# Plain fp32 products in every projection of a hybrid decoder step, and the merge adds on GpSimd

## The chip, the cores and the metric

The kernel runs on one core of one Trainium2 chip. The metric is the device time of one execution in microseconds (us). TensorE (PE) multiplies, VectorE (DVE) and GpSimd (POOL) do elementwise work, ScalarE (ACT) does activations and copies, and SyncE (SP) issues the DMA transfers. Only PE writes PSUM here, and ACT and DVE read it.

## What is computed

One layer of a hybrid decoder for a prompt of 1024 tokens and 8 single decode tokens (1032 columns in all), in fp32:

```
h      = rms_norm(x) * norm_w
proj   = h @ w_in + b_in            # 1024 x 10248; split into four branches, their gates, merge gates
out_a  = gated delta rule, out_b = RG-LRU, out_c = forgetting attention, out_m = attention into 256 memory tokens
up_n   = out_n @ w_branch[n]        # four products, 512 -> 1024
merged = sum_n sigmoid(mgate_n) * up_n
y      = x + merged @ w_out         # 1024 -> 1024
```

The memory tokens are projected too: `rms_norm(mem) @ w_mem_kv`, 1024 x 1024 for 256 tokens.

## The kernel before

**Tiles and products.** All weights of the projections are cut into 120 tiles of 128 output channels: 80 of `w_in` (8 blocks k of 128 input channels each), 8 of `w_mem_kv` (8 blocks), and 32 of `w_branch` (4 blocks). They are used in a fixed order in time, tile t from buffer `t % 2`. `project_step(t, k)` (L272) issues the matmuls of one tile and one block: the activations are streamed as three groups of 344 columns (256 columns for the memory tokens) against the tile's 128x128 block. A step for `w_in` tiles is issued 640 times, for `w_branch` 128 times, for memory tiles 64 times.

**Products in three passes.** Each operand is kept as two rounded halves of type fp32r, high and low. For each step the kernel issues three matmuls per group: high weight by high activation, high weight by low activation, low weight by high activation (L276 to L279), so nine matmuls in a step of three groups. ACT makes the high half of each weight tile (`split_hi`, L245) and GpSimd the low half (`split_lo`, L254); the memory tiles' low halves come from DVE. The splits are put by hand into the programs of ACT and GpSimd, between other work, and PE waits at k = 0 of each tile for `w_lo`. The load of tile t on SP's queue waits for the low half of tile t-2. Activations are split in the same way: `hH, hL` in `setup` (ACT then DVE), the memory tokens, each branch output in `BranchIn` (a product on DVE, a copy on ACT, a subtraction on DVE), and the merged output in `merge_and_output`, where the factor 0.5 is put in as well.

**Stages.** Setup; 12 tiles for the delta rule's q, k and v with their convolution; 4 gate tiles; 8 memory tiles; the delta rule, with 18 merge gate tiles put between its steps; fk, fv, fq; the forgetting attention with 10 more gate tiles in between; the merges of branches 2 and 0; RG-LRU; the merge of branch 1; mq; the memory attention with 4 tiles in between; the merge of branch 3 and the output projection. PE's order of work is written out by hand, and each engine runs its own program, tied to the others by semaphores. Small products (attention, delta rule, the RG-LRU blocks at L2208) are plain fp32 matmuls already.

**Merge.** `Merge` (L1034) projects the 8 tiles of a branch. For each, DVE computes (gate + 1) * PSUM into a slot of `m_th` (three slots), which also empties the PSUM banks, and then, except for the first branch merged, adds the slot to `merged` (L1127). The add tells `summed`, for which the reload of the slot waits. In `merge_and_output` (L1188) ACT and DVE then make `hH` and `hL` of each merged tile, `w_out` is split by ACT and GpSimd, and `part` (L1302) streams 512 columns of `w_out` against 128 tokens, three matmuls for each of 8 blocks in each of 18 units (u = output half, token tile). DVE adds x to each unit and SP stores it. Units 0 and 1 run their blocks k = 0 to 6 before either takes k = 7.

**Ends of stages.** At three places `joined` (L175) ends with a barrier of all engines (L194).

Of the kernel before, what the change touches and what calls it, by code (L numbers as in the profile page):

```python
# [17 lines left out]
F32R = mybir.dt.float32r  # L18
# [6 lines left out]
P = 128  # L25
# [7 lines left out]
H = 4  # L33
# [12 lines left out]
RSQRT_SEED = float(0x5F3759DF)  # L46

# [77 lines left out]
class Kernel:  # L125


    def __init__(self, nc, ins, outs, ctx):
# [3 lines left out]
        self.hH, self.hL = sb("hH", [P, KD, TOK], F32R), sb("hL", [P, KD, TOK], F32R)  # L132
        self.raw = sb("w_raw", [P, 2, KD, P])
        self.wH, self.wL = sb("wH", [P, 2, KD, P], F32R), sb("wL", [P, 2, KD, P], F32R)
# [14 lines left out]
        at = nc.sbuf_base  # L149
        self.OT = sb("branch_in", [P, H, TOK])  # L150
        self.OT_r = self.rounded("branch_in_r", at)
        self.dn_convs = self.dn_space.enter_context(nc.sbuf_tensor("dn_conv_states", [P, 12, 24], F32))

        self.w_loaded = [sem("w_loaded0"), sem("w_loaded1")]
        self.w_hi, self.w_lo = sem("w_hi"), sem("w_lo")
# [3 lines left out]
        self.at_load = self.at_hi = self.at_lo = 0  # L159
# [37 lines left out]
    def rounded(self, name, at):  # L197

        return self.nc.alloc_sbuf_tensor_at(name, [P, H, TOK], F32R, offset=at)

    @contextmanager
    def gate_buffer(self, name):

        at = self.nc.sbuf_base
        with self.nc.sbuf_tensor(name, [P, H, TOK], F32) as G:
            yield G, self.rounded(name + "_r", at)

# [37 lines left out]
    def split_hi(self, act, upto):  # L245
        for t in range(self.at_hi, min(upto, len(self.tiles))):
            nk = self.tiles[t][1]
            act.wait_ge(self.w_loaded[t % 2], 16 * (t // 2 + 1))
            if t >= 2:
                act.wait_ge(self.tile_done, t - 1)  # L250
            act.activation(self.wH[:, t % 2, 0:nk], self.raw[:, t % 2, 0:nk], ACT.Identity).then_inc(self.w_hi, 1)  # L251
            self.at_hi = t + 1

    def split_lo(self, pool, upto):  # L254
        for t in range(self.at_lo, min(upto, len(self.tiles))):
            nk = self.tiles[t][1]
            pool.wait_ge(self.w_hi, t + 1)
            pool.tensor_tensor(self.wL[:, t % 2, 0:nk], self.raw[:, t % 2, 0:nk],  # L258
                               self.wH[:, t % 2, 0:nk].bitcast(F32), ALU.subtract).then_inc(self.w_lo, 1)
            self.at_lo = t + 1  # L260
# [11 lines left out]
    def project_step(self, pe, t, xH, xL, k, groups=3, cols=G3):  # L272

        _, nk, _, b = self.tiles[t]
        if k == 0:
            pe.wait_ge(self.w_lo, t + 1)  # L276
            before = [u for u in range(t) if self.tiles[u][3] == b]
            if before:
                pe.wait_ge(*self.emptied(before[-1]))  # L279
        for n, (w, x) in enumerate(((self.wH, xH), (self.wH, xL), (self.wL, xH))):  # L280
            for g in range(groups):
                last = pe.matmul(self.ps[:, b + g, 0:cols], w[:, t % 2, k], x[:, k, g * cols:(g + 1) * cols],  # L282
                                 start=(k == 0 and n == 0), stop=(k == nk - 1 and n == 2))
        if k == nk - 1:
            last.then_inc(self.tile_done, 1)

    def project(self, pe, t, xH, xL, groups=3, cols=G3, meanwhile=None, ahead=None):

        for k in range(self.tiles[t][1]):
            if ahead:  # L290
                ahead(k)
            self.project_step(pe, t, xH, xL, k, groups, cols)
            if meanwhile:
                meanwhile(k)


def setup(K):
# [3 lines left out]
    LOWS = [(0, 0), (0, 1)] + [x for k in range(6) for x in ((1, k), (0, k + 2))] + [(1, 6), (1, 7)]  # L301
# [3 lines left out]
    for x, part in enumerate(TURNS):  # L305
        BANK[part] = 3 + x if x < 5 else BANK[LOWS[x - 5]]
    with ExitStack() as c:
# [4 lines left out]
        NW, HS = sb("norm_cols", [P, KD]), sb("h_sample", [P, KD, NB])  # L312
# [8 lines left out]
        xT, hi, lo = K.sem("x_transposed"), K.sem("h_hi"), K.sem("h_lo")  # L321
        sample, sampleT = K.sem("h_sample_steps"), K.sem("h_sample_turned")
# [22 lines left out]
        cols = lambda g: slice(512 * g, 512 * g + 512)  # L345
        HSP = K.ps[:, 0, 0:KD * NB]

        @block.sync
        def _(sp):
# [6 lines left out]
            K.loads(sp, 1)  # L356
            for dst, src in par_dmas:
                sp.dma_start(dst, src).then_inc(par_in, 16)
            K.loads(sp, 2)
# [5 lines left out]
        def _(pool):  # L365
# [5 lines left out]
            K.split_lo(pool, 2)  # L371

        @block.scalar
        def _(act):
            a = K.A(act)

            def high(x):
                g, k = TURNS[x]
                act.wait_ge(xT, x + 1)
                act.activation(K.hH[:, k, cols(g)], psum(g, k), ACT.Identity, scale=NW[:, k:k + 1]).then_inc(hi, 1)  # L380
# [7 lines left out]
            K.split_hi(act, 1)  # L388
            act.wait_ge(nw_in, 16)
            high(0)  # L390
            high(1)
# [3 lines left out]
            for x in range(2, 5):  # L395
                high(x)
            act.wait_ge(sample, 1)
            act.activation(K.hH[:, :, SEQ:TOK], HS[:], ACT.Identity).then_inc(sample, 1)
            for x in range(5, 10):
                high(x)  # L400
            K.split_hi(act, 2)
            for x in range(10, len(TURNS)):
                high(x)
# [11 lines left out]
        def _(dve):  # L415
# [11 lines left out]
            def low(g, k):  # L427
                dve.wait_ge(hi, TURNS.index((g, k)) + 1)
                dve.scalar_tensor_tensor(K.hL[:, k, cols(g)], psum(g, k), NW[:, k:k + 1],
                                         K.hH[:, k, cols(g)].bitcast(F32), ALU.mult, ALU.subtract).then_inc(lo, 1)  # L430
# [11 lines left out]
            for x, part in enumerate(LOWS):  # L442
                low(*part)
                if x == 0:
                    dve.wait_ge(sampleT, 1)
                    dve.tensor_tensor(HS[:], HSP.rearrange("p (k b) -> p k b", b=NB),
                                      NW[:].unsqueeze(2).broadcast_to([P, KD, NB]), ALU.mult).then_inc(sample, 1)
                if x == 1:
                    dve.wait_ge(sample, 2)
                    dve.tensor_tensor(K.hL[:, :, SEQ:TOK], HS[:], K.hH[:, :, SEQ:TOK].bitcast(F32), ALU.subtract  # L450
                                      ).then_inc(sample, 1)

        def turn(pe, x):
            g, k = TURNS[x]
            if x >= 5:
                pe.wait_ge(lo, x - 4)
# [30 lines left out]
        def left(eng):  # L487
            eng.wait_ge(lo, 2 * KD)
            eng.wait_ge(tab, 4)
            eng.wait_ge(sample, 3)  # L490

        def ready(pe, k):

            if k == 0:
                pe.wait_ge(sample, 3)
            for x in range(7 + 2 * k, min(9 + 2 * k, len(TURNS))):
                turn(pe, x)
            if k == KD - 1:
                pe.wait_ge(lo, 2 * KD)
                tables(pe)  # L500
            pe.wait_ge(lo, LOWS.index((1, k)) + 1)
# [4 lines left out]
class SmallColumns:  # L506
# [7 lines left out]
    def __init__(self, K, sb):  # L514
        M = self.M
        self.K = K
        self.W, self.WH, self.WL = sb("sw", [P, KD, M]), sb("swH", [P, KD, M], F32R), sb("swL", [P, KD, M], F32R)
# [9 lines left out]
                  ("loaded", "prep", "split", "done", "z", "t1", "u", "val", "beta", "tr", "cum", "moved", "rowT",  # L527
# [51 lines left out]
    def act_split(self, act):  # L579
# [2696 lines left out]
```

## Time and profile before

| | |
|---|---|
| median of three runs | 1780.56 us (1778.57 to 1784.09) |
| profiled execution | 1779.63 us, of it 1777.9 us span |
| granted TensorE clock, mean | 0.983 of 2.4 GHz |
| PE busy, weight loads busy | 95%, 90% of the span |
| DVE, ACT, POOL busy | 44%, 30%, 29% |
| DMA | 163.21 MB, 92 GB/s, one busy queue |

The span is the time from the first to the last recorded instruction; 1.7 us lie around it. A busy PE counts the time in which at least one matmul is in its pipeline. Two matmuls one behind the other overlap in the records, so a matmul's duration is longer than what it adds; what one adds is seen from the starts of neighbours, or from a long uniform stretch divided by its count.

### The profile page before, as it was taken

The page shows a single profiled execution, that of the slowest core. Times are in us where ns is not written, and L with a number is a line of the kernel's source. Part 1 is how long each engine was busy: PE and PEld are TensorE (multiplying, and loading weights), DVE is VectorE, ACT ScalarE, POOL GpSimd, SP SyncE. Part 2 cuts the span into 40 slices and gives each one's busy share as a digit, 9 for nine tenths or more (in the row PEclk, how much of TensorE's full clock was granted, in tenths as well). Part 3 has the DMA queues.
Part 4 walks back from the last instruction along what each step waited for, and adds up shares of the span by engine and source line. Part 5 has one row for each costly group of instructions (what it writes and reads, how often), then busy time and mean ns, then how long its engine had stood idle before and what let it go on. Part 6 is the DMA issues. An engine that isn't in the chain of part 4 may idle for free. (4 is left out here: it accounts for less than half of the span.)

```text
span 1777.9 us, 26816 instructions
## 1 busy us (share of the span) xinstructions
PE 1683.3 (95%) x11027; PEld 1609.0 (90%) x11027; DVE 787.0 (44%) x1199; ACT 533.3 (30%) x895; POOL 512.5 (29%) x388
## 2 busy tenths in 40 slices
PE   5999998999999998899999999999999989999999
PEld 5899998999999998899889898999989988899976
DVE  5485742333333334550365511145657540744711
ACT  6223333222222222132234323221145212554300
POOL 1343325333344314511344431212211121012310
PEclk9999999999999999899999999999999999999999
DMA  4211144222222115423255341234310332433531
GB/s 135 49 39 48 48 131 134 66 66 66 54 66 66 48 48 160 142 72 92 88 165 154 104 146 66 90 96 154 84 47 14 108 96 66 142 98 114 159 94 54
DMA packets 189367, 163.21 MB, mean 92 GB/s; under 512 B 18381, under 2 KB 157056, under 8 KB 188727
## 3 DMA queue, kind: packets, MB, share of 16 engines
q1 hardware_dynamic: 189246, 161.51, 31.0%
q8 instruction: 88, 1.44, 0.3%
q14 instruction: 33, 0.26, 0.0%
HBM read 131.38 MB, written 30.22 MB: 91 GB/s over the span
## 5 line engine op out<-in xcount | busy, mean ns | idle before, releaser
L258 POOL TENSOR_TENSOR wL<-w_raw,wH 128x1024 fp32r<-128x1024 f32 (+1 forms) x114 | 247.4, 2170 | 887.6 <-ACT wH L251 887.6
L282 PE MATMUL ps<-hH,wH 128*128 128x344 f32 x1920 | 449.3, 343 | 27.0 <-POOL wL L258 11.0
L282 PE MATMUL ps<-hL,wH 128*128 128x344 f32 x1920 | 412.2, 323 | 0.0
L282 PE MATMUL ps<-hH,wL 128*128 128x344 f32 x1920 | 409.8, 322 | 0.0
L282 PEld LDWEIGHTS ps<-hH,wH 128*128 128x128 f32 x1920 | 315.1, 192 | 40.5 <-issue 23.6
L282 PEld LDWEIGHTS ps<-hL,wH 128*128 128x128 f32 x1920 | 328.3, 191 | 0.0
L282 PEld LDWEIGHTS ps<-hH,wL 128*128 128x128 f32 x1920 | 325.3, 190 | 0.0
L251 ACT ACTIVATE wH<-w_raw 128x1024 fp32r<-128x1024 f32 (+1 forms) x120 | 112.7, 939 | 124.4 <-PE ps L282 99.3
L2743 POOL TENSOR_SCALAR fa_logits<-fox_c_bc,token_scalars 128x128 f32<-128x128 f32 (+7 forms) x32 | 58.2, 1820 | 67.5 <-PE ps L2768 50.1
L2886 DVE SCALAR_TENSOR_TENSOR fa_logits<-ps,fox_rq,fa_logits 128x512 f32<-128x512 f32 (+3 forms) x48 | 28.2, 612 | 106.5 <-POOL fa_logits L2744 59.6
L1730 ACT ACTIVATE d_m<-ps 128x512 f32<-128x512 f32 x48 | 28.6, 595 | 142.3 <-PE ps L1906 142.3
L282 PE MATMUL ps<-branch_in_r,wH 128*128 128x344 f32 x288 | 61.1, 320 | 0.0
L1122 DVE SCALAR_TENSOR_TENSOR m_th<-m_th,ps 128x1032 f32<-128x1032 f32 x24 | 29.5, 1228 | 62.5 <-PE ps L282 57.6
L1803 DVE COPY_PREDICATED d_x<-dn_lo,ps 128x512 f32<-128x512 int8 x40 | 29.6, 741 | 56.2 <-PE ps L1923 56.0
L1906 PE MATMUL ps<-d_x,d_nu 128*128 128x128 f32 x384 | 51.2, 276 | 1.5 <-DVE d_x L1803 1.5
L1906 PEld LDWEIGHTS ps<-d_x,d_nu 128*128 128x128 f32 x384 | 48.4, 191 | 3.1 <-DVE d_x L1803 3.1
L2998 ACT ACTIVATE fa_pT<-ps 128x512 f32<-128x512 f32 (+3 forms) x48 | 23.4, 488 | 89.9 <-PE ps L2768 89.9
L1809 DVE COPY d_y<-ps 128x512 f32<-128x512 f32 x40 | 27.6, 690 | 51.2 <-PE ps L1912 51.2
L1298 DVE TENSOR_TENSOR m_th<-ps,m_th 128x512 f32<-128x512 f32 (+1 forms) x18 | 12.4, 691 | 83.5 <-PE ps L1309 83.5
L282 PEld LDWEIGHTS ps<-branch_in_r,wH 128*128 128x128 f32 x288 | 48.6, 188 | 0.0
L2759 PE MATMUL ps<-merged 128*128 128x512 f32 (+3 forms) x96 | 38.1, 507 | 7.6 <-DVE fa_logits L2886 7.5
L1127 DVE TENSOR_TENSOR merged<-merged,m_th 128x1032 f32<-128x1032 f32 x24 | 42.8, 1782 | 0.8
(558 smaller groups left out, 2815.2 us busy)
## 6 DMA issues: line engine op xcount, KB each, us to landing
w_raw<-in_w_in SPq DMA_DIRECT2D x80, 512.0 KB, 5.3
m_th<-gate_spill SPq DMA_DIRECT2D x28, 516.0 KB, 4.3
gate_spill<-d_gate SPq DMA_DIRECT2D x18, 516.0 KB, 3.0
fa_kv<-in_cache_fox_k SPq DMA_DIRECT2D x32, 256.0 KB, 3.1
fa_kv<-in_cache_fox_v SPq DMA_DIRECT2D x32, 256.0 KB, 3.1
w_raw<-in_w_branch SPq DMA_DIRECT2D x32, 256.0 KB, 2.9
gate_spill<-fa_gate SPq DMA_DIRECT2D x10, 516.0 KB
x_rows<-in_x_prompt SPq DMA_DIRECT2D x8, 512.0 KB, 6.5
```

What stands on the lines that cost most here:

```text
L251: act.activation(self.wH[:, t % 2, 0:nk], self.raw[:, t % 2, 0:nk], ACT.Identity).then_inc(self.w_hi, 1)
L258: pool.tensor_tensor(self.wL[:, t % 2, 0:nk], self.raw[:, t % 2, 0:nk], self.wH[:, t % 2, 0:nk].bitcast(F32), ALU.subtract).then_inc(self. ...
L282: last = pe.matmul(self.ps[:, b + g, 0:cols], w[:, t % 2, k], x[:, k, g * cols:(g + 1) * cols], start=(k == 0 and n == 0), stop=(k == nk - ...
L1122: dve.scalar_tensor_tensor(o.rearrange("p (a b) -> p a b", a=3), TH[:, d % NT].rearrange("p (a b) -> p a b", a=3), 1.0, K.psum(t), ALU.add ...
L1127: dve.tensor_tensor(K.merged[:, d], K.merged[:, d], o, ALU.add).then_inc(self.summed, 1)
L1730: act.activation(M1[:], BM, ACT.Identity).then_inc(S["m1e"], 1)
L1803: dve.copy_predicated(X[:], mb(LO[:, l]), BX).then_inc(S["upx"], 1)
L1809: dve.tensor_copy(Y[:], BY).then_inc(S["upy"], 1)
L1906: last = pe.matmul(BM[:, h], NU[:, ch % 2, h], X[:, h], start=True, stop=True)
L2743: g.do(pool.tensor_scalar(lg, C[:, 0:w], K.TK[:, t, 1, h:h + 1], None, ALU.subtract))
L2759: pe.matmul(K.ps[:, 3 + x % 2, 0:w], Q(h, slice(t * P, (t + 1) * P)), KT[:, h, a:a + w], start=True, stop=True).then_inc(N["s"], 1)
L2886: ins = dve.scalar_tensor_tensor(lg[:, a:a + m], K.ps[:, 3 + x % 2, 0:m], rq, lg[:, a:a + m], ALU.mult, ALU.subtract)
```

## The change

Every projection becomes one plain fp32 matmul per group and block where there were three of halves. All splits go (114 on GpSimd, 120 on ACT and 4 on DVE for the weight tiles, those of the activations and of `w_out`). The weight buffers, now of one copy, become a ring of 6 slots, and SP loads two tiles further ahead. In `setup` ACT and DVE take turns at making `h`. `BranchIn` writes its product into the gate's buffer and nothing else. The add into `merged` goes from DVE to GpSimd. `merge_and_output` reads `merged` directly, loads `w_out` as two transfers of 2 MB, and puts the factor 0.5 into the last DVE step.

```diff
+SLOTS = 6
+AHEAD = SLOTS - 4
...
-    def loads(self, sp, upto):
+    def load_tiles(self, sp, upto):
         for t in range(self.at_load, min(upto, len(self.tiles))):
             src, nk = self.tiles[t][0:2]
-            if t >= 2:
-                sp.wait_ge(self.w_lo, t - 1)
-            sp.dma_start(self.raw[:, t % 2, 0:nk], src).then_inc(self.w_loaded[t % 2], 16)
+            if t >= SLOTS:
+                sp.wait_ge(self.tile_done, t - SLOTS + 1)
+            sp.dma_start(self.w[:, t % SLOTS, 0:nk], src).then_inc(self.w_loaded[t % SLOTS], 16)
...
+    def loads(self, sp, upto):
+        self.load_tiles(sp, upto + AHEAD)
...
         if k == 0:
-            pe.wait_ge(self.w_lo, t + 1)
+            pe.wait_ge(self.w_loaded[t % SLOTS], 16 * (t // SLOTS + 1))
...
-        for n, (w, x) in enumerate(((self.wH, xH), (self.wH, xL), (self.wL, xH))):
-            for g in range(groups):
-                last = pe.matmul(self.ps[:, b + g, 0:cols], w[:, t % 2, k], x[:, k, g * cols:(g + 1) * cols],
-                                 start=(k == 0 and n == 0), stop=(k == nk - 1 and n == 2))
+        for g in range(groups):
+            last = pe.matmul(self.ps[:, b + g, 0:cols], self.w[:, t % SLOTS, k], x[:, k, g * cols:(g + 1) * cols],
+                             start=(k == 0), stop=(k == nk - 1))
...
-        dve.tensor_tensor(self.SRC[:, j], self.G[:, j], self.SRC[:, j], ALU.mult).then_inc(self.prod, 1)
+        dve.tensor_tensor(self.G[:, j], self.G[:, j], self.SRC[:, j], ALU.mult).then_inc(self.prod, 1)
...
+    def pool(self, pool):
+        K, TH = self.K, self.TH
+        if self.first:
+            return
+        self.before(pool)
         for d in range(KD):
+            pool.wait_ge(*K.emptied(self.branch[d]))
+            pool.tensor_tensor(K.merged[:, d], K.merged[:, d], TH[:, d % self.NT], ALU.add
+                               ).then_inc(self.summed, 1)
...
-            if not self.first:
-                dve.wait_ge(*K.emptied(t))
-                dve.tensor_tensor(K.merged[:, d], K.merged[:, d], o, ALU.add).then_inc(self.summed, 1)
...
-                m.sync(sp, lambda sp, d: weights(d) if d < 4 else None)
-                sp.wait_ge(K.tile_done, m.end)
-                weights(4)
+                m.sync(sp, lambda sp, d: weights(d - 1) if d in (1, 2) else None)
...
-                    passes = [(k, x, w) for k in ks for x, w in ((K.hH, WH), (K.hL, WH), (K.hH, WL))]
-                    for q, (k, x, w) in enumerate(passes):
-                        if u == 0 and q % 3 == 0:
-                            pe.wait_ge(lo, k + 1)
-                        last = pe.matmul(K.ps[0:n, bank(u)], x[:, k, t * P:t * P + n], w[e][:, k],
-                                         start=(begin and q == 0), stop=(end and q == len(passes) - 1))
+                    for k in ks:
+                        if u == 0:
+                            pe.wait_ge(m.summed, k + 1)
+                        last = pe.matmul(K.ps[0:n, bank(u)], K.merged[:, k, t * P:t * P + n], W[:, k, cols(e)],
+                                         start=(begin and k == ks[0]), stop=(end and k == ks[-1]))
```

How PE's work moves is seen at the passage from the last branch's tiles to the output projection. Before, PE's rows there read (`b_m_gate_r` and `branch_in_r` are the halves of the branch output, `o_wH` and `o_wL` those of `w_out`, `hH` and `hL` those of the merged output):

```order
L282 MATMUL ps<-b_m_gate_r,wH 128x344 x3
L282 MATMUL ps<-branch_in_r,wH 128x344 x3
L282 MATMUL ps<-b_m_gate_r,wL 128x344 x3
L1309 MATMUL ps<-o_wH,hH 128x512
L1309 MATMUL ps<-o_wH,hL 128x512
L1309 MATMUL ps<-o_wL,hH 128x512
```

Now, from the gate tile of this branch to the end of the output projection, they read (`b_m_gate` is the branch output, `o_w` is `w_out`):

```order
L255 MATMUL ps<-h,w 128x344 x24
L255 MATMUL ps<-b_m_gate,w 128x344 x96
L1193 MATMUL ps<-o_w,merged 128x512 x64
L1193 MATMUL ps<-o_w,merged 8x512 x8
L1193 MATMUL ps<-o_w,merged 128x512 x64
L1193 MATMUL ps<-o_w,merged 8x512 x8
```

One matmul of the program stands where three stood, at the same places between PE's other work.

On GpSimd, from the end of branch 0's merge through RG-LRU to the end of branch 1's merge, the rows were (L258 the weight splits, L2167 and L728 fills for RG-LRU):

```order
L258 TENSOR_TENSOR wL<-w_raw,wH 128x512 x7
L258 TENSOR_TENSOR wL<-w_raw,wH 128x1024
L721 UNCONDITIONAL_BRANCH
L2167 MEMSET l_blocks 128x1024
L728 MEMSET cb_in 128x2x3
L258 TENSOR_TENSOR wL<-w_raw,wH 128x1024 x5
L948 UNCONDITIONAL_BRANCH
L258 TENSOR_TENSOR wL<-w_raw,wH 128x1024 x3
L1158 UNCONDITIONAL_BRANCH
L258 TENSOR_TENSOR wL<-w_raw,wH 128x1024
L258 TENSOR_TENSOR wL<-w_raw,wH 128x512 x8
```

and now they are (L1040 the adds):

```order
L1040 TENSOR_TENSOR merged<-merged,m_th 128x1032 x8
L684 UNCONDITIONAL_BRANCH
L2037 MEMSET l_blocks 128x1024
L691 MEMSET cb_in 128x2x3
L1090 UNCONDITIONAL_BRANCH
L1040 TENSOR_TENSOR merged<-merged,m_th 128x1032 x8
L175 UNCONDITIONAL_BRANCH
```

The splits have left GpSimd, and the eight adds of each of three merges have come to it from DVE, where each stood behind its L1122.

## Rows read from the trace of the kernel before

**Rows 1.** The page: busy time of each engine, and the granted clock in 40 slices.
```profile
PE 1683.3 (95%) x11027; PEld 1609.0 (90%) x11027; DVE 787.0 (44%) x1199; ACT 533.3 (30%) x895; POOL 512.5 (29%) x388
PEclk9999999999999999899999999999999999999999
```

**Rows 2.** Busy time by stretch: us, (x instructions), clock, DMA share, GB/s.
```profile
1170.00:1300.00 130.00, 130.00 (x818) 129.66 (x817) 68.49 (x72) 21.11 (x27) 31.22 (x22) 0.99 0.37 110
700.00:760.00 60.00, 48.37 (x281) 47.35 (x281) 36.67 (x56) 11.86 (x14) 35.68 (x25) 0.89 0.37 111
860.00:1130.00 270.00, 256.09 (x1699) 237.22 (x1700) 109.10 (x174) 92.01 (x208) 96.63 (x70) 0.98 0.43 128
```

**Rows 3.** What PE waited for: us in total, times, longest us.
```profile
PE ps L458 <- DVE x_rows L425: 16.1, 1, 16.1
PE ps L282 <- POOL wL L258: 12.7, 5, 5.5
PE ps L282 <- PEq L194: 7.7, 2, 4.4
PE ps L2759 <- DVE fa_logits L2886: 7.5, 4, 3.8
PE ps L2326 <- ACT merged L2336: 4.9, 1, 4.9
PE ps L282 <- ACT d_gate L1714: 4.6, 9, 1.3
PE ps L282 <- DVE wL L258: 3.6, 1, 3.6
PE ps L282 <- DVE c_low L1031: 2.3, 1, 2.3
```

**Rows 4.** Groups of matmuls by shape: xcount, busy us, mean ns, idle before.
```profile
L282 PE MATMUL ps<-hH,wH 128*128 128x344 f32 x1920 | 449.3, 343 | 27.0 <-POOL wL L258 11.0 <-PEq L194 7.7 <-ACT d_gate L1714 4.6
L282 PE MATMUL ps<-branch_in_r,wH 128*128 128x344 f32 x288 | 61.1, 320 | 0.0
L643 PE MATMUL ps<-hH,swH 128*12 128x344 f32 x24 | 5.1, 320 | 0.0
L2208 PE MATMUL ps<-branch_in,l_blocks 128*128 128x344 f32 x48 | 15.9, 454 | 2.0 <-ACT l_a L2236 2.0
```

**Rows 5.** Timeline of PE, plain and split products: start us, us, x records.
```profile
1309.96 1.32 PE L2208 MATMUL ps<-branch_in,l_blocks 128*128 128x344 f32 x4
1310.86 0.90 PE L282 MATMUL ps<-hH,wH 128*128 128x344 f32 x3
1312.52 1.32 PE L2208 MATMUL ps<-branch_in,l_blocks 128*128 128x344 f32 x4
```

**Rows 6.** Timeline of PE, products of 512 and of 256 columns.
```profile
907.70 0.59 PE L2759 MATMUL ps<-merged 128*128 128x512 f32 x1
930.77 1.02 PE L2759 MATMUL ps<-merged 128*128 128x512 f32 x2
264.39 0.28 PE L282 MATMUL ps<-memH,wL 128*128 128x256 f32 x1
264.51 0.28 PE L282 MATMUL ps<-memH,wH 128*128 128x256 f32 x1
```

**Rows 7.** The chain that ended last, its last long piece.
```profile
1673.85 100.08 PE ps L1309 x432
```

**Rows 8.** Splits on GpSimd and adds on DVE: groups by shape, then timeline.
```profile
L258 POOL TENSOR_TENSOR wL<-w_raw,wH 128x1024 fp32r<-128x1024 f32 x82 | 205.5, 2506 | 705.6 <-ACT wH L251 705.5
L1127 DVE TENSOR_TENSOR merged<-merged,m_th 128x1032 f32<-128x1032 f32 x24 | 42.8, 1782 | 0.8
1433.51 2.41 POOL L258 TENSOR_TENSOR wL<-w_raw,wH 128x1024 fp32r<-128x1024 f32 x1 [4.83 <-ACT wH L251]
1433.65 3.36 DVE L1127 TENSOR_TENSOR merged<-merged,m_th 128x1032 f32<-128x1032 f32 x1
1439.33 1.23 DVE L1127 TENSOR_TENSOR merged<-merged,m_th 128x1032 f32<-128x1032 f32 x1
```

More of the change, by code:

```diff
@@ L345, in setup, with made_upto @@
         cols = lambda g: slice(512 * g, 512 * g + 512)
+        def made_upto(eng, x):
+            for q in range(2):
+                if x >= q:
+                    eng.wait_ge(h_by[q], (x - q) // 2 + 1)
         HSP = K.ps[:, 0, 0:KD * NB]
@@ L394, in _ @@
                 act.activation(X[0:n, t], X[0:n, t], ACT.Identity, scale=RS[0:n, t:t + 1]).then_inc(by_act, 1)
[L395 to L403, printed above, removed]
+            for x in range(2, len(TURNS), 2):
+                weighted(x)
             act.wait_ge(tabT, 1)
@@ L441, in _ @@
             dve.wait_ge(nw_in, 16)
[L442 to L451, printed above, removed]
+            weighted(1)
+            dve.wait_ge(sampleT, 1)
+            dve.tensor_tensor(K.h[:, :, SEQ:TOK], HSP.rearrange("p (k b) -> p k b", b=NB),
+                              NW[:].unsqueeze(2).broadcast_to([P, KD, NB]), ALU.mult).then_inc(sample, 1)
+            for x in range(3, len(TURNS), 2):
+                weighted(x)
         def turn(pe, x):
@@ L638, in pe_logits @@
         K, N = self.K, self.N
-        pe.wait_ge(N["split"], 3)
+        pe.wait_ge(N["loaded"], 16 * 8)
         for k in range(KD):
-            for n, (w, x) in enumerate(((self.WH, K.hH), (self.WH, K.hL), (self.WL, K.hH))):
-                for g in range(3):
-                    last = pe.matmul(K.ps[0:self.M, 3 + g, 0:G3], w[:, k], x[:, k, g * G3:(g + 1) * G3],
-                                     start=(k == 0 and n == 0), stop=(k == KD - 1 and n == 2))
+            for g in range(3):
+                last = pe.matmul(K.ps[0:self.M, 3 + g, 0:G3], self.W[:, k], K.h[:, k, g * G3:(g + 1) * G3],
+                                 start=(k == 0), stop=(k == KD - 1))
         last.then_inc(N["done"], 1)
@@ L713, in _ @@
                 if small:
+                    K.loads(sp, t0 + 3)
                     small.sync_loads(sp)
@@ L902, in pe_last, with gate_branch @@
     def pe_last(self, pe): pass
-def gate_branch(K, t0, name, G, tag, side=None, spill=None, fetch=None, fresh=False,
-                next_by_dve=False):
+def gate_branch(K, t0, name, G, tag, side=None, spill=None, fetch=None, fresh=False):
     nc = K.nc
@@ L1077, in sync, with act @@
             self.late.late_sync(sp)
-    def pool(self, pool, upto):
-        self.K.split_lo(pool, upto)
-    def act(self, act, upto, each=None):
+    def act(self, act):
         K, t0 = self.K, self.t0
-        K.split_hi(act, t0 + 2)
         self.before(act)
-        if not self.prepared:
-            for j in range(H):
-                self.br.act_hi(act, j)
         for x, d in enumerate(self.here):
@@ L1156, in _ @@
                 m.sync(sp)
+            @block.scalar
+            def _(act):
+                m.act(act)
             @block.gpsimd
             def _(pool):
-                m.pool(pool, m.end + 1)
-            @block.scalar
-            def _(act):
-                m.act(act, m.end + 1)
+                m.pool(pool)
             @block.vector
@@ L1233, in _ @@
                     load(u)
-                for e in range(5, KD):
-                    weights(e)
                 for u, (e, t) in enumerate(units):
@@ L1611, in late_left @@
                 eng.wait_ge(S["unit"], 1)
[L1613 to L1614 removed]
+        project_tiles(K, t_kv, 8, None, units.KV, "mk", x=units.MN, cols=MEM,
+                      fresh=(units.N["out"], 32), first=(units.Y["made"], KD), late=FirstChunk(),
                       stores=[(K.emptied(t_kv + e), K.d_mkv[e], units.KV[:, e]) for e in range(8)])
@@ L2410, in _ @@
                         side.pool_part(pool, j)
-                if not by_dve:
-                    K.split_lo(pool, end + 1 if preload else end)
             @block.scalar
@@ L2457, in meanwhile @@
                             norms(pe, j - 1, range((k - 2) * TT8 // 6, (k - 1) * TT8 // 6))
-                    K.project(pe, t0 + j, xH, xL, groups=3 if row is not None else 1,
+                    K.project(pe, t0 + j, x, groups=3 if row is not None else 1,
                               cols=G3 if row is not None else cols, meanwhile=meanwhile)
```

312 lines of the change are left out of this document (92 added, 220 removed).

## The prediction

> **What bounds the kernel now.** I read the page first. PE has a matmul in flight for 1683.3 of 1777.9 us, weight loads are busy 90% of the span, and no other engine is above 44%; the granted clock is at its upper level (2.4 GHz) in nearly every slice [rows 1]. The table by stretch then says that this is so in the stages too: from 1170 to 1300 us, where PE does nothing but projection products, it is busy for 130.00 of 130.00 us, and in the forgetting attention (860 to 1130 us) still for 256.09 of 270; only a few places such as 700 to 760 us have holes, and there the clock falls to 0.89 on the mean [rows 2]. The list of waits says what the holes are: 94.6 us of idle PE in all (1777.9 - 1683.3), the largest being the wait for the first rows of x (16.1 us, setup) and the waits for low halves of weights (12.7 us by GpSimd, 3.6 us by DVE) [rows 3]. So time goes by what PE's stream costs, and work of ACT, DVE and GpSimd counts only where it is in rows 3.
>
> **What one product costs, before and after.** Split products first. In the uniform stretch 818 matmuls of 344 columns take 130.00 us [rows 2], which is 158.9 ns for one and 477 ns for three. The durations of some 320 ns [rows 4] overlap and are not what one costs.
>
> Plain products are in the trace as well, with the very same shape: the RG-LRU blocks, L2208. The program has 24 of them and the profile 48 records [rows 4], so one plain product is two records. Four records standing in a row last 1.32 us from the first start to the last end, and one lasts 0.454 [rows 4, 5]; the three distances between starts are then (1.32 - 0.454) / 3 = 0.289 us each. The check is the period: 1312.52 - 1309.96 = 2.56 us for four such records and one split step of nine matmuls [rows 5], and 4 x 0.289 + 9 x 0.1575 = 2.57. (The start at 1310.86, right behind the fourth plain record, is a matmul that is recorded as begun while it waits in the pipe.) One plain product is thus 0.578 us against 0.477 us: fewer instructions, but 0.101 us dearer for each group and block, 0.303 us for a step of three groups.
>
> Of weight loads the rows show that a plain record has one, as a split record has, and takes 0.289 us where the split one takes 0.159 [rows 2, 4, 5]: the loads are beside the streaming and not what paces it. The change takes away a third of the loads of the projections. The Trainium skill's "Perfetto Trace Analysis", section Identifying the Most-Contended Engine, tells one to judge TensorE's headroom by the busy share of weight loads and not of matmuls; read with the 90% of [rows 1] it would make this change look like a large gain, where the row on plain records makes it a loss. What the time would be if loads did pace PE is worked out as the third rival below, from rows alone.
>
> **The sum over PE.** Projection steps of three groups: 640 + 128 = 768. 768 x 0.303 = +233 us. The small columns of the delta rule (L643, 24 records of each kind [rows 4], 8 steps): +2.4 us. Memory tokens: two split matmuls of 256 columns start 0.12 us apart [rows 6], three are 0.36; plain, 256 columns scaled from 0.578 us for 344 are 0.43; 64 x 0.07 = +4.5 us. Output projection: 432 matmuls take 100.08 us [rows 7], 0.695 us for three; a plain product of 512 columns is two records that start 1.02 - 0.59 = 0.43 us apart [rows 6], 0.86 us; 18 units x 8 blocks = 144, 144 x 0.165 = +23.8 us. Together +264 us on PE. The bounds of this term are narrow: with 0.470 us for three split matmuls (the check above) it would be +280, with 0.286 us for a plain record +250.
>
> **What comes back.** Waits of PE that name a split: 12.7 + 3.6 us for weights, 2.3 for the low half of branch 2's output [rows 3]. All these go: the loads land in a few us and are now held in six slots. That is 18.6 us. The idle time in the records leaves out the first part of each wait, in which the last matmul drains, and around such holes the clock is granted at its lower level (1.2 GHz) for a while: 0.89 on the mean over the 60 us from 700 to 760 us [rows 2] is some 13 us at the lower level, in part with work in them. For drains and clock together I take 6 us. Then waits in which splits stood in the way of others: GpSimd prepares the bias tiles of the forgetting attention between splits of 2.5 us each [rows 8], and PE waits 7.5 us for DVE's logits behind it; ACT's 4.9 us before L2326 stand behind the delta rule's decode work, which shares GpSimd with the splits [rows 3]. Also each bulk step between two steps of a chain is now 0.3 us longer and hides more of the chain. I take 8 of these 12.4 us. Together 18.6 + 6 + 8 = 33 us back. The bounds: nothing back, if every hole is filled by another wait, and 60 us back, if of the 94.6 us of idle time only x's 16.1, the barriers' 7.7 and some 10 at the ends of stages are left. 33 lies near the rows that name a split.
>
> **What the other edits cost.** The removed ACT, DVE and GpSimd work was beside PE; beyond the above it gives nothing. The adds: GpSimd needs 2.41 to 2.5 us for a subtraction of 1024 columns [rows 8], so for 1032 columns some 2.5 us against 1.23 to 3.36 us on DVE (3.36 when GpSimd worked beside it). A branch tile on PE will last 4 x 1.73 = 6.9 us, and one add falls to each, so it is hidden; if that cover were gone, 24 adds would cost 24 x 2.5 = 60 us. The last add is bare at one place, the barrier behind branch 1's merge: +1.3 us. In the last merge, block 7 of the output waits for the eighth add, 1.2 + 2.5 us after the last tile, behind 14 products of 0.86 us: hidden. Behind an add on GpSimd nothing is queued but fills for the next stage. On SP, two transfers of 2 MB now stand before the gate tiles of branch 3; at the 110 GB/s of the uniform stretch [rows 2] 4 MB are 38 us, and PE needs 13.9 + 3 x 6.9 = 34 us to reach the tile that would miss its gate, so 0 to 5 us, and I take 1. In setup three more weight tiles are loaded ahead of small tables: 0 to 8 us, against which stands a cheaper making of h (one pass in turn by two engines instead of two passes): 0 together.
>
> **Forecast.** 1779.6 (the profiled execution, 1 us under the median of the runs) + 264 - 33 + 1.3 + 1 = 2013 us. I say 2013.
>
> **Rivals.**
> *The waits stay* (nothing or little comes back). For it: a wait in rows 3 has other causes next in line; the chain through GpSimd or the DMA may be just behind the split. Against it: weights land early and other engines lose a fifth of their work. Time: 1780 + 264 + 0 to 15 for the output weights and setup = 2044 to 2059 us.
> *More comes back.* The chains of both attentions and of the delta rule's decode lose all their holes: 60 us back, 1987 us.
> *Weight loads are the bound*, the one case that ends on the other side. If a record costs what it costs because of its weight load, 158.9 ns whatever its passes, then 2 records stand for 3 and each projection product saves 158.9 ns: 768 x 3 x 0.1589 = 366 us, and 144 x 0.232 = 33 us in the output, giving 1380 us. The point from which it decides is a plain record under 0.238 us (half of 0.477). For it: the 90% [rows 1]. Against it: a plain record of 344 columns has one weight load too and takes 0.289 us, one of 512 columns 0.43 [rows 5, 6]; the cost goes by columns.
> *The change doesn't do what it says*: the plain products would be compiled to something as dear as the three halves, 1780 us. Against it stand the 24 products of L2208 in 48 records.
> *GpSimd's adds become the bound*: they would need over 6.9 us each, against 2.5 us in the row; the price would be at most 60 us, 2073 us.
>
> **How the numbers follow.** Forecast 0.64; waits stay 0.17; more comes back 0.15; GpSimd or DMA as a new bound 0.02; weight loads 0.01; change as dear as before 0.01. A measurement of this kernel tells about 0.3% (5 us) from no change. Slower holds all but the last two: 0.98; faster 0.01, same 0.01. The forecast alone spans 2000 to 2030; taking in most of both neighbours the range is 1988 to 2046.
>
> **What will show it.** Right: PE's records fall from 11027 to about 8490 (2304 + 24 + 64 + 144 = 2536 fewer, one for each product), PE stays at 95% or more, plain records of 344 columns stand 0.289 us apart in projection stretches, a `w_in` tile takes 13.9 us, a branch tile 6.9, the output projection 144 x 0.86 = 124 us where it was 100. No wait of PE names a weight beyond a few us; GpSimd's adds take 2.4 to 2.6 us and PE never waits for one in a merge. DVE busy falls by some 100 us, GpSimd's by some 200. Wrong: a record spacing other than 0.289 in long stretches (my term rests on bursts of four), a granted clock that falls because the plain stream is another load for the chip, or PE waiting for DMA or `summed` for more than 15 us.

## The result: about 209 us slower, and the profile after

The changed kernel takes 1988.57 us (median of 4 runs, 1987.89 to 1989.3), the kernel before on the same chip 1780.38 us: ratio 1.1166, 95% interval [1.1147, 1.1186]. A second set of 6 runs gave 1989.05 us, ratio 1.1172 [1.1144, 1.1201]. The profiled execution took 1989.3 us with a span of 1987.2. It is slower, as forecast, but by 209.7 us between the two profiled executions where 233 were forecast; the stated range began at 1988 us, so the time lies at its very edge.

The page of the changed kernel: its busy times, the granted clock in 40 slices, and three of the groups (count, busy us and mean ns, idle before).

```profile
PE 1932.6 (97%) x8491; PEld 1347.6 (68%) x8491; DVE 622.9 (31%) x1127; ACT 393.4 (20%) x733; POOL 289.7 (15%) x290
PEclk9999999999999999999999999999999999999999
L255 PE MATMUL ps<-h,w 128*128 128x344 f32 x3840 | 1181.5, 456 | 17.6 <-PEq L192 8.8
L1040 POOL TENSOR_TENSOR merged<-merged,m_th 128x1032 f32<-128x1032 f32 x24 | 56.8, 2366 | 627.1 <-DVE m_th L1057 627.1
L1193 PE MATMUL ps<-o_w,merged 128*128 128x512 f32 (+1 forms) x288 | 124.2, 592 | 0.0
```

Against [rows 1]: 2536 fewer records on PE, and 249.3 us more with one in flight. DVE is 164 us less busy, ACT 140, POOL 223. The idle time of PE fell from 94.6 to 54.6 us. Waits of PE after (of those left out here the longest is 3.2 us, for `mem_rq`, as before):

```profile
PE ps L424 <- DVE x_rows L394: 16.3, 1, 16.3
PE ps L255 <- PEq L192: 8.8, 2, 5.5
PE ps L255 <- ACT d_gate L1588: 4.6, 9, 1.3
PE ps L255 <- ACT fa_gate L2396: 2.9, 4, 1.3
PE ps L2196 <- ACT merged L2206: 2.2, 1, 2.2
PE ps L446 <- ACT x_rows L370: 1.8, 1, 1.8
PE ps L2617 <- DVE fa_logits L2744: 0.8, 1, 0.8
```

Beside [rows 3]: the three waits that named a low half are gone (VectorE had made six of the weight tiles' low halves, not the four that the section on the change counts); the logits' is 0.8 us instead of 7.5, the turn of the keys into rows (L2206, before L2336) 2.2 instead of 4.9. The barriers' grew, 7.7 to 8.8; the waits for the first rows of x (16.1 to 16.3) and for `fa_gate` (2.5 to 2.9) are nearly as they were.

Two equal stages give the step's price without any waits in them. The 32 steps of the forgetting attention's gate fill this stretch before, and the second one after (columns as in [rows 2]):

```profile
1109.70:1155.30 45.60, 45.60 (x290) 45.60 (x290) 7.65 (x3) 10.29 (x11) 9.62 (x4) 1.00 0.29 87
```
```profile
1203.40:1259.00 55.60, 55.60 (x193) 36.57 (x193) 3.70 (x3) 6.83 (x7) 0.00 (x0) 1.00 0.19 62
```

32 x 9 = 288 records in 45.5 us are 158 ns each, 32 x 6 = 192 in 55.6 us are 289.6 ns: a step went from 1.422 to 1.738 us, by 0.316. The merge of branch 0, also without waits, went from 45.5 to 55.5 us in 32 steps, 0.3125. I take 0.314 us from here on, where the prediction had 0.303.

Where time came back is seen by stage. The length of a stage here is from the start of its first projection matmul to that of the next stage; "steps" is 0.314 us for each projection step of three groups (in the memory tiles the 4.5 us forecast, in the output 23.8); "back" is steps less what the stage grew.

| Stage | before | after | steps | back |
|---|---|---|---|---|
| Memory tiles | 33.7 | 27.6 | 4.5 | 10.6 |
| Keys, with the delta rule's decode | 55.2 | 55.5 | 10.0 | 9.7 |
| Values | 65.5 | 71.2 | 10.0 | 4.3 |
| Forgetting attention | 249.1 | 262.6 | 25.1 | 11.6 |
| Merge of branch 1 | 73.2 | 89.4 | 15.1 | -1.1 |
| Merge of branch 3 | 58.5 | 70.9 | 12.6 | 0.2 |
| Output projection | 99.8 | 123.6 | 23.8 | 0.0 |

These rows hold 35 of the 65 us that came back in all (that sum is worked out below). Another 11 lie ahead of the memory tiles (setup and the first 16 tiles: 31.5 us longer for 42.6 of steps and small columns) and 5 in the delta rule; the other 14 are spread over stages not measured one by one.

The first two as stretches of before, then of after:

```profile
255.70:289.40 33.70, 26.66 (x194) 25.82 (x192) 10.26 (x7) 14.09 (x20) 15.43 (x12) 0.90 0.54 153
680.70:736.00 55.30, 48.54 (x291) 47.99 (x290) 29.94 (x50) 8.27 (x8) 40.67 (x28) 0.94 0.52 157
```
```profile
287.10:314.70 27.60, 27.60 (x129) 24.29 (x128) 1.23 (x1) 6.02 (x11) 9.95 (x10) 1.00 0.68 188
746.60:802.10 55.50, 55.50 (x193) 36.47 (x192) 30.91 (x54) 4.49 (x4) 31.06 (x24) 1.00 0.59 176
```

PE has a product in flight throughout, and the clock is at its upper level, 2.4 GHz, where it was 0.90 and 0.94 on the mean. What the lower level costs stands in the timeline of before around the 5.5 us wait of [rows 3] (start us, us, idle before in brackets):

```profile
702.05 0.63 PE L282 MATMUL ps<-hH,wH 128*128 128x344 f32 x3
702.52 0.64 PE L282 MATMUL ps<-hL,wH 128*128 128x344 f32 x3
702.99 0.62 PE L282 MATMUL ps<-hH,wL 128*128 128x344 f32 x3
709.13 1.23 PE L282 MATMUL ps<-hH,wH 128*128 128x344 f32 x3 [5.52 <-POOL wL L258]
710.15 1.06 PE L282 MATMUL ps<-hL,wH 128*128 128x344 f32 x3
711.01 1.06 PE L282 MATMUL ps<-hH,wL 128*128 128x344 f32 x3
```

Each row is a group of three records. The groups start 0.47 us apart ahead of the hole and 0.86 to 1.02 us behind it, and the granted clock of that stretch is 0.50:

```profile
709.13:714.46 5.33, 5.33 (x19) 5.33 (x20) 5.16 (x8) 0.00 (x0) 5.04 (x5) 0.50 0.46 169
```

The ninth group behind the one at 702.99 starts at 715.54 us, 12.55 us later, where 9 x 0.47 = 4.2 would do. The hole cost 8.3 us, 2.8 more than the 5.5 that the list of waits has for it.

### The profile page after: what moved, and what is told of

Read it like the earlier page. It is cut to its first block and busy times, and to the rows that moved or that the text cites. A ratio compares the mean times of both kernels' runs of the same rounds, so it can differ in the third digit from the quotient of the medians.

```text
span 1987.2 us, 21302 instructions
## 1 busy us (share of the span) xinstructions
PE 1932.6 (97%) x8491; PEld 1347.6 (68%) x8491; DVE 622.9 (31%) x1127; ACT 393.4 (20%) x733; POOL 289.7 (15%) x290
## 3 DMA queue, kind: packets, MB, share of 16 engines
q1 hardware_dynamic: 183006, 161.51, 27.6%
## 5 line engine op out<-in xcount | busy, mean ns | idle before, releaser
L255 PE MATMUL ps<-h,w 128*128 128x344 f32 x3840 | 1181.5, 456 | 17.6 <-PEq L192 8.8
L255 PEld LDWEIGHTS ps<-h,w 128*128 128x128 f32 x3840 | 708.9, 191 | 345.7 <-issue 30.7
L1040 POOL TENSOR_TENSOR merged<-merged,m_th 128x1032 f32<-128x1032 f32 x24 | 56.8, 2366 | 627.1 <-DVE m_th L1057 627.1
L1193 PE MATMUL ps<-o_w,merged 128*128 128x512 f32 (+1 forms) x288 | 124.2, 592 | 0.0
L255 PE MATMUL ps<-b_m_gate,w 128*128 128x344 f32 x384 | 111.5, 452 | 0.0
L1193 PEld LDWEIGHTS ps<-o_w,merged 128*128 128x128 f32 (+1 forms) x288 | 51.3, 179 | 72.3 <-issue 72.1
L255 PEld LDWEIGHTS ps<-b_m_gate,w 128*128 128x128 f32 x384 | 72.9, 190 | 37.9
L255 PE MATMUL ps<-c_gate,w 128*128 128x344 f32 x192 | 55.7, 452 | 0.0
L255 PE MATMUL ps<-z_gate,w 128*128 128x344 f32 x192 | 55.7, 452 | 0.0
L1673 DVE COPY_PREDICATED d_x<-dn_lo,ps 128x512 f32<-128x512 int8 x40 | 29.2, 729 | 70.9 <-PE ps L1793 70.9
L1793 PEld LDWEIGHTS ps<-d_m,d_y 128*128 128x128 f32 x320 | 41.6, 191 | 8.3 <-issue 1.8
L1182 DVE SCALAR_TENSOR_TENSOR m_th<-ps,m_th 128x512 f32<-128x512 f32 (+1 forms) x18 | 12.4, 690 | 111.0 <-PE ps L1193 111.0
L1679 DVE COPY d_y<-ps 128x512 f32<-128x512 f32 x40 | 27.6, 690 | 60.8 <-PE ps L1782 60.8
```

Of the source, the lines that this page charges most:

```text
L255: last = pe.matmul(self.ps[:, b + g, 0:cols], self.w[:, t % SLOTS, k], x[:, k, g * cols:(g + 1) * cols], start=(k == 0), stop=(k == nk - 1))
L1040: pool.tensor_tensor(K.merged[:, d], K.merged[:, d], TH[:, d % self.NT], ALU.add).then_inc(self.summed, 1)
L1193: last = pe.matmul(K.ps[0:n, bank(u)], K.merged[:, k, t * P:t * P + n], W[:, k, cols(e)], start=(begin and k == ks[0]), stop=(end and k == ...
L1673: dve.copy_predicated(X[:], mb(LO[:, l]), BX).then_inc(S["upx"], 1)
L1679: dve.tensor_copy(Y[:], BY).then_inc(S["upy"], 1)
L1793: last = pe.matmul(BX[:, h], Y[:, h], M1[:, h], start=True, stop=True)
```

## Experiments

**What the split work is worth beside dear steps.** The kernel before with all its splits, its two weight buffers and its adds on VectorE; only the matmuls are plain:

```diff
-        for n, (w, x) in enumerate(((self.wH, xH), (self.wH, xL), (self.wL, xH))):
-                last = pe.matmul(..., w[:, t % 2, k], x[:, k, ...], ...)
+        for g in range(groups):
+            last = pe.matmul(..., self.wH[:, t % 2, k].bitcast(F32), xH[:, k, ...].bitcast(F32), ...)
```

> The kernel before with all its split work, its two weight buffers and its adds on VectorE, but with one plain product of the two high halves where it had three matmuls (the products with a low half are left out). Theory 1 (split work made the waits): the waits stay, 1780 + 264 less some 10 for longer cover = 2030 to 2045 us. Theory 2 (longer steps hide them): 1990 to 2005 us.

Measured: 2007.32 us, ratio 1.1286 [1.1249, 1.1323], 2.3 us over theory 2's end and far from theory 1. Steps of 272 us (768 x 0.314 and the 30.7 us of small columns, memory and output) cost 227 us, so 45 us came back with every split still made. PE is idle for 66.2 us of it (2005.6 - 1939.4) instead of 94.6. In its list of waits the splits are smaller, not gone, and the two waits that the prediction put down to work behind the splits have shrunk nearly as far as in the changed kernel (4.9 to 2.7 and 7.5 to 1.0 us):

```profile
PE ps L281 <- POOL wL L258: 4.6, 3, 3.0
PE ps L281 <- DVE wL L258: 3.9, 1, 3.9
PE ps L2324 <- ACT merged L2334: 2.7, 1, 2.7
PE ps L2757 <- DVE fa_logits L2884: 1.0, 2, 0.7
```

**The prefetch ring.** The changed kernel with four weight buffers for six.

```diff
-SLOTS = 6
+SLOTS = 4
```

> The changed kernel with a ring of 4 weight slots and no loads further ahead than before. If the longer prefetch carries part of what came back, 5 to 15 us slower than the changed kernel with waits of PE for weights, above all in the memory tiles (512 KB for each 3.5 us of PE); if the loads were never late, the same 1988 us within 1 us. I expect 1990.

Measured: 1990.05 us, ratio 1.119 [1.1153, 1.1227], which overlaps the changed kernel's, and the one wait that names a weight is 0.3 us, in the memory tiles. Four or six buffers make no difference that can be told; two without splits were not tried.

**The adds, from both sides.** The changed kernel with the adds back on VectorE, in two sets of runs:

```diff
-            pool.wait_ge(*K.emptied(self.branch[d]))
-            pool.tensor_tensor(K.merged[:, d], K.merged[:, d], TH[:, d % self.NT], ALU.add ...
+                dve.wait_ge(*K.emptied(t))
+                dve.tensor_tensor(K.merged[:, d], K.merged[:, d], o, ALU.add).then_inc(self.summed, 1)
```

> The changed kernel with the adds into the merged output back on VectorE behind each step that empties PSUM. The forecast said that the move costs 1.3 us at the barrier behind branch 1's merge and nothing else: 1987 us, a change of 0 to -1.5 us. The rival, that the shared work of both engines in the merges slows something that PE waits for, would make it 5 us or more faster.

Measured: 1984.17 us, ratio 1.115 [1.1116, 1.1185]. To see whether that 4 us is real, both were run once more on one chip.

> The changed kernel itself beside the one with the adds on VectorE, on the same chip: 1988 to 1989 us.

> The adds back on VectorE once more, beside the changed kernel: from its traces 1.2 us less at the barrier behind branch 1's merge is certain, the other 3 us were half-speed windows. If these fall by chance, the difference is 1 to 3 us; if the adds on GpSimd cause them, 4 us or more again.

Measured: 1989.05 and 1989.05 us, ratios 1.1172 [1.1144, 1.1201] and 1.1164 [1.1138, 1.119]. The 4 us did not repeat: the medians are equal, where even chance alone was expected to leave 1 to 3 us. The traces differ by 1.2 us at the barrier behind branch 1's merge (8.8 us of waits against 7.6), which the times cannot tell from none.

The same edit put alone into the kernel before, where GpSimd still makes the splits and takes them in turn with the adds:

```diff
+            if not self.first:
+                pool.wait_ge(*K.emptied(self.branch[d]))
+                pool.tensor_tensor(K.merged[:, d], K.merged[:, d], self.TH[:, d % self.NT], ALU.add ...
-                dve.tensor_tensor(K.merged[:, d], K.merged[:, d], o, ALU.add).then_inc(self.summed, 1)
```

> The kernel before, split products and their split work kept, with one edit: GpSimd instead of VectorE adds each merge tile into the merged output (24 additions, 2.37 us each on GpSimd in the profile of the changed kernel, 1.23 to 3.36 us on VectorE before). Theory 1 (the additions carry no time, whichever engine does them): 1778 to 1783 us, as the kernel before. Theory 2 (behind its share of the weight splits GpSimd's additions come late, and TensorE waits for weights or accumulators in the three merges that add): each of 24 additions can hold back one GpSimd split by up to 2.4 us, so up to 24 x 2.4 = 57 us, and 1785 us or more.

Measured: 1786.79 us, ratio 1.0024 [1.0007, 1.004]: a little slower, in the range of theory 2 by its lower end. The waits for GpSimd's splits grew from the 12.7 us of [rows 3] and the barriers' from 7.7 to 8.9, and the adds last 2.69 us on the mean:

```profile
PE ps L282 <- POOL wL L258: 15.9, 9, 6.2
L1090 POOL TENSOR_TENSOR merged<-merged,m_th 128x1032 f32<-128x1032 f32 x24 | 64.5, 2689 | 42.7 <-DVE m_th L1134 42.7
```

The last merge grew from 58.5 to 61.0 us, with three of those waits (1.8 us) in it. The 1.2 us at the barrier is paid in both kernels; the rest is paid only where the splits are on GpSimd too. Only this one order of splits and adds was tried.

**What the split work is worth beside cheap steps.** The changed kernel (no splits, six buffers, adds on GpSimd) with three fast passes for one plain product in the projections. All three use one weight tile, a rounded third of the first, so the output is another; the output projection and the small columns stay plain. A first form, three passes over the operands as they are and in the output too, gave no time; it had been expected at 1725 to 1735 us if the split work made the waits, and at 1765 to 1780 if dear steps hide them.

```diff
-            last = pe.matmul(..., self.w[:, t % SLOTS, k], x[:, k, ...], start=(k == 0), stop=(k == nk - 1))
+            for n in range(3): ...
+                last = pe.matmul(..., self.wc[:, k], x[:, k, ...], start=(k == 0 and n == 0), ...)
```

> The changed kernel with three fp32r matmuls for each projection product, all on one weight tile that is rounded once in setup (the products' values are left out of the question: every tile multiplies by that one weight tile; the loads and the waits for them stay). The output projection and the small columns stay plain. So PE's stream is that of the kernel before but for +26 us, and nothing is split. The cross of two causes: split work on or off, steps cheap or dear. The kernel with dear steps and split work stood at 2007, the changed one at 1988: split work is worth 19 us beside dear steps. Theory 1 (holes are filled by whichever cause goes first): beside cheap steps split work is worth more, 35 to 45 us, so 1780 + 26 - 40 = 1766 (1760 to 1772). Theory 2 (the two add up): 1780 + 26 - 19 = 1787.

Measured: 1767.76 us, ratio 0.9925 [0.9902, 0.9948]: theory 1. Less the plain output (23.8) and small columns (2.4) it is 1741.6 us with cheap steps and no splits, between the two figures expected of the first form. That gives four corners:

| | with split work | without | difference |
|---|---|---|---|
| cheap steps | 1780.5 | 1741.6 | 38.9 |
| dear steps | 2007.3 | 1988.6 | 18.7 |
| steps cost (of 272) | 226.8 | 247.0 | |

Taking either away first fills most of the same holes: 39 by the splits and then 25 by the steps, or 45 by the steps and then 19 by the splits; 64 us by either way. The intervals of the ratios are 3.5 to 7 us to each side, so 39 and 19 are apart by more than the noise, but neither is exact.

The waits of PE show the exchange. With no split made and cheap steps, the turn of the keys waits longer than before (11.6 us for 4.9), and half of the logits' wait stays (3.8 for 7.5):

```profile
PE ps L2210 <- ACT merged L2220: 11.6, 1, 11.6
PE ps L2631 <- DVE fa_logits L2758: 3.8, 2, 3.0
```

**Single places in the kernel before.** The memory tiles alone plain, their weights going straight into the split's buffers:

```diff
+            if t in self.plain: continue          # in split_hi and split_lo
+        if t in self.plain:
+            passes = ((None, xH),)
```

> The kernel before, with plain fp32 in the eight memory tiles alone: there plain costs least (+4.5 us, 0.43 against 0.36 us for 256 columns), and the waits for splits stood close (7.4 us in three waits and their clock). The weights of these tiles go straight into the six buffers. If the holes go: 1780 + 4.5 - 7.4 - 3 = 1774 us, and faster than both kernels. If other waits take their place: 1780 to 1785.

Measured: 1778.64 us, ratio 0.9983 [0.9965, 1.0002], not told from no change, and between the two expected times. By its trace the stage went from 33.7 to 30.6 us though its products are dearer, so the late splits cost more there than the products; in the time of the kernel this gain cannot be seen.

The order of the decode alone. `POOL_AT` says after which of the four tiles' splits GpSimd makes which of the decode's eight state updates (the expectation below calls it a table of chunks):

```diff
-    POOL_AT = ((0, 1, 2), (3, 4, 5), (6, 7), ())
+    POOL_AT = ((0, 1), (2, 3), (4, 5), (6, 7))
```

> The kernel before with one edit: in the streamed decode GpSimd takes one of each pair of weight chunks by a balanced table, so that its splits don't come in a bunch. The trace of before has TensorE waiting 5.5 us for a GpSimd split at 703 us, in the stage from 681 to 736 us. Theory 1 (part of what came back in that stage, 9.4 us in the changed kernel, is this late split): 3 to 6 us less, 1774 to 1778 us. Theory 2 (the wait only moves to another late split or to the load behind it): 1779 to 1783 us.

Measured: 1784.76 us, ratio 1.002 [1.0007, 1.0034]. Theory 1 fell, and the time is above the 1783 us of theory 2 as well. The stage did shrink, from 55.2 to 47.0 us, but the next grew from 65.5 to 75.5. The waits of both stages together (before, the turn of the keys into rows took 4.9 us and GpSimd's splits 6.8):

```profile
PE ps L2326 <- ACT merged L2336: 15.6, 1, 15.6
PE ps L282 <- POOL wL L258: 1.3, 1, 1.3
```

And why, in the timeline of ScalarE there, and of GpSimd's last state update:

```profile
746.57 0.60 ACT L2336 ACTIVATE merged<-ps 128x512 f32<-128x512 f32 x1 [5.06 <-DMA out_dn_state_s<-e_state]
733.27 1.26 POOL L2083 TENSOR_TENSOR e_state<-e_state,e_add 128x512 f32<-128x512 f32 x1
```

The copy of the turned keys waits for the decode's state to be stored, and that for GpSimd's last update: in this trace, in that of before and in that of the last experiment below, the copy starts 13.3 to 13.4 us after the start of that update. In the balanced order GpSimd makes three splits between its updates instead of two (the third at 724.20 us, 2.85 us long), so PE reached the turn some 8 us earlier and found the chain 3 us later than before.

The balanced order joined with plain memory tiles, and ScalarE's split of the next input tile ahead of its wait for TensorE:

> The kernel before with plain fp32 products in the eight memory tiles alone (their weights go straight into the split's buffers), the balanced table of the streamed decode, and in the projections ScalarE splits the next input tile ahead of the evacuation that waits for TensorE. The memory tiles cost 4.5 us of longer steps and took 3.1 us less in all when they alone were plain. Theory 1 (late splits at these three places are waits of their own): 1768 to 1775 us. Theory 2 (each hole is filled by the next cause as one goes): 1776 to 1783 us, no different from the kernel before.

Measured: 1779.97 us, ratio 0.9997 [0.9984, 1.0009]. This is theory 2's range, with 12.9 us of wait at the turn.

**The chain behind the second hole.** VectorE makes the two splits that stood between the updates; GpSimd makes the next one behind its last update, where it stood before as well:

```diff
                 for j in range(n):
-                    K.split_lo(pool, t0 + j + 2)
                     if j == 0:
+                        K.split_lo(pool, t0 + 2)
+                        side.split_at = {2: t0 + 2, 5: t0 + 3}
+                        K.at_lo = t0 + 4
...
+                if b in self.split_at:
+                    K.split_one(dve, self.split_at[b])
```

> The kernel before with one edit in the streamed decode (stage of the forgetting attention's keys): of the four weight splits that GpSimd makes between its eight state updates there (2.4 to 2.9 us each) VectorE makes two and GpSimd makes the rest after its last update. In the balanced kernel TensorE came through this stage 8.2 us faster and then waited 10.7 us longer at the turn of the keys into rows, whose copy on ScalarE waits for the store of the decode's state, 12 us behind GpSimd's last update (731.45 us in the trace of before, 734.5 us in the balanced one). Theory 1 (the second hole is this chain through GpSimd, and the splits in it delay it): the chain ends some 7 us earlier, at about 724 us, TensorE keeps the 8 us of the first hole and waits about 5 us at the turn: both stages take 112 to 115 us for 120.7, and the kernel 1771 to 1776 us. Theory 2 (the store is held by something else, a DMA or VectorE's own chain): the wait at the turn stays 12 us or more, both stages 119 us or more, 1779 to 1785 us.

Measured: 1776.83 us, ratio 0.9974 [0.9958, 0.999], faster than both kernels by a little, and 0.8 us above theory 1's range. The chain moved as one piece, but by less than expected. The last update, then the copy:

```profile
727.85 1.26 POOL L2089 TENSOR_TENSOR e_state<-e_state,e_add 128x512 f32<-128x512 f32 x1
741.17 0.60 ACT L2344 ACTIVATE merged<-ps 128x512 f32<-128x512 f32 x1 [5.07 <-DMA out_dn_state_s<-e_state]
```

In the trace of before these start at 730.21 and 743.64 us, 2.4 and 2.5 us later; both stages together went from 120.7 to 118.5 us, where theory 1 had 112 to 115 and theory 2 at least 119. The mechanism of theory 1 holds, its size does not. The two splits had taken 5.7 us (2.87 and 2.82), not the 7 expected; the 24 operations of the updates, with VectorE splitting beside them, now last 33.3 us together for 30.7; and so the chain gained 2.4. A wait of 4.9 us for the split behind the updates took the place of the first hole.

## Why the prediction failed: one term was mis-sized, the others held

**Right: what a plain product is.** Records fell by 2536 to 8491. The pace was read from bursts of four (0.289 us); the long streams show 0.2896, and the split record stands at 158 ns. The step of 0.303 us was 0.011 too small, for the most part since one stretch had given 158.9 ns for a split record, and the clock of that stretch was 0.99 on the mean [rows 2] and not 1.00: 8 us over 768 steps. The output took 123.6 us for the 124 forecast. The time of the kernel follows what its matmuls cost, not how many weights are loaded.

**Right: loads don't pace.** The share of weight loads fell from 90% to 68% while the time rose 11.7%. In the stretch from 1203.4 to 1259.0 us, plain records follow each other every 289.6 ns, and the load of each takes 190 ns (36.57 us for 192): the stream is without a gap and the loads are not what fills it. The rival of 1380 us is excluded. The Trainium skill's "Perfetto Trace Analysis", section Identifying the Most-Contended Engine, has TensorE's headroom judged by two measures, the share of peak arithmetic and the busy share of weight loads. For the second, this trace does not agree: a load share of 66% in that stretch is no third of free time in a plain stream. The first was not worked out here.

**Right: the adds.** 2.37 us for each on GpSimd (2.5 forecast), 1.2 us bare at one barrier (1.3), and PE never waits for one. That the adds cost more where splits share the engine was not said; the kernel before with this edit alone loses 0.2%.

**Right: output weights and setup at about nothing.** The last merge took 70.9 us, 12.4 more for 12.6 of steps. Waits for the first rows are 16.3 us for 16.1, and the first projection matmul starts at 26.7 us for 28.8.

**Failed: "What comes back", 33 us.** With the prediction's own 264 us of steps and 2.3 of edits, 264 + 2.3 - 209.7 = 57 us came back; with the step as measured, 272 + 2.3 - 209.7 = 65. So *More comes back* (1987 us), which had 0.15, was the case that happened, and the true size lies at or just over the upper bound of 60. This term was 32 us too small and the step 8 us too small; the two errors have opposite signs in the sum, so the forecast was only 24 us off and the range was met at its edge partly by luck. By parts:
- Waits that name a split: 18.6 forecast, 18.6 gone.
- Waits behind them: 8 of 12.4 forecast, 9.4 gone (fa_logits 6.7, the keys' turn 2.7). The size was right, the cause for the most part not: with all splits made and dear steps 8.7 of the 9.4 are gone too, and with no splits and cheap steps the logits' wait only halves while the turn's grows to 11.6.
- Waits that the prediction left at nothing: 40.0 us of idle time went in all, so 12.0 in many places of 2 us and less, among them ScalarE's rows of x (3.5 to 1.8, L394 before, L370 after) and the RG-LRU's l_a (2.0 to nothing).
- Drains and clock: 6 forecast, 17 to 25 left over (57 or 65 less 40.0). The mean clock went from 0.983 to 0.994; 2 x 0.017 x 1777.9 = 60 us were spent at 1.2 GHz before, 2 x 0.006 x 1987.2 = 24 after. By the traces PE had a matmul in flight for 50.3 us of the first and for 21.0 of the second. At half pace that is 25.1 and 10.5 us lost, so up to 15 us came back by the clock. For the drains, an estimate: PE's lists have 54 waits before and 28 after, and the drain ahead of the 5.5 us hole is 0.15 us (703.61 less 702.99 + 0.47), so some 4 us. The rest, up to 6 us, stays open.

The step behind the error: I priced the waits by asking which of them name a removed operation, and gave the longer steps ("hides more of the chain") only a part of 8 us. PE waits where a chain of other engines, whose time is fixed, outlasts PE's own work beside it, and dearer steps shorten such waits whoever is named in them. The runs show it by size: 45 us came back with all splits still made, and 25 with none made.

**Not foreseen: the causes overlap.** 18.6 us of waits named splits, but their removal is worth 39 us beside cheap steps and 19 beside dear ones. And a named wait can be worth nothing: the balanced decode removed the 5.5 us for a split, and the chain through the state's store, hidden behind it, took all of it back. With dear steps the turn waits only 2.2 us, since PE arrives later.

## What to carry to other kernels

Price the pacing engine's own stream first, from a long stretch with nothing else in it and the clock at 1.00 throughout. When that stream gets slower, count as coming back not only the waits that name what was removed but every wait that does not scale with it, and the stretch at the lower clock behind each. A hole in front of a second chain is worth only the distance to that chain, so follow the next wait back before pricing the first.

## What the runs showed of the hardware

A float32 product of 128 x 128 by 344 columns keeps one pace over 55.6 us, 289.6 ns for each of its two records; the fast form's record takes 158 ns, so that two plain records (579 ns) cost 22% more than three fast ones (474 ns). The plain stream was not granted a lower clock: 1.00 in that stretch. Behind a hole of 5.5 us the granted clock is at 1.2 GHz (0.50) for 5.3 us of work and three fast records take 0.86 to 1.02 us instead of 0.47. An addition of 128 x 1032 float32 takes 2.37 us on GpSimd where nothing else of weight runs there and 2.69 on the mean where it stands between splits. Moving two splits of 128 x 1024 from GpSimd to VectorE made GpSimd's 24 operations beside them longer, 33.3 us together for 30.7.
